# Hyena: signal spectra from even and odd times, a filter's sums on GpSimd, the inverse in two halves of frequencies; gating columns between the modulation's quarters

## The chip, the cores and the metric

The kernel runs on one core of a Trainium2 chip, as one program written out by hand for the five engines: TensorE (PE, with its weight loads PEld), VectorE (DVE), ScalarE (ACT), GpSimd (POOL) and SyncE (SP, which only issues transfers). The engines work in order, each on its own queue, and wait for one another by semaphores. The metric is the device time of one execution in microseconds.

## The reference, cut to what matters

One layer of a diffusion model on 256 latent tokens and 256 context tokens of width 2048, in fp32. The conditioning vector gives shifts and scales; the modulated tokens `h` go through one wide projection. From it come a gated DeltaNet branch (16 heads), a Hyena branch and gates; the branches are merged, normalised, and a retrieval network over 16384 experts (PEER) follows.

The change touches two places. The first is the projection's 64 gating columns (decay and beta of the DeltaNet): `ab = h @ w_in[:, OFF_AB:OFF_HY]`. The second is the Hyena branch:

```
filt = sin-network(positions) * exponential window        # 2 directions x 2 orders x 2048 channels
circ = concat(filt[:,0], 0, reversed filt[1:,1]);  F = rfft(circ)
long_conv(u, F, skip) = irfft(rfft(u, 2n) * F)[:n] + u * skip
y = x1 * long_conv(v, F[0]);  out = x2 * long_conv(y, F[1])
```

The kernel does the transforms as matmuls with tables of cosines and sines, at 256 odd half-frequencies.

## The kernel before

**The start.** 16 tiles of modulation weights (2 MB each, four ring places) come in by SyncE's queue. TensorE turns them, a quarter of four tiles at a time (`ada_rows`, L507), into a quarter of the shift and scale rows; `ada_turn` (L520) turns the rows into columns; VectorE's `modulate` (L1156) applies them to the four 128-row blocks of `hT` that belong to this quarter. With all four quarters modulated, 16 matmuls (L557 to L561) make the gating columns from `hT` and `w_ab`; VectorE copies them out (L1207, `abT`), eight small matmuls turn them, and the projection of `z` follows (`z_project`, L548). The weights `w_ab` are requested behind the last modulation tile (L384).

**The Hyena convolution.** 2048 channels in four blocks `n` of 512, and two orders `o`, give eight passes `c = 2n + o` of `convolve` (L714). The 256 times are stored even times first, odd times second, and the frequencies so that the second half mirrors the first: then a spectrum at the second half of the frequencies is the even part minus the odd part (with a sign for the sine), where the first half is their sum. The filter's spectrum is made this way already: TensorE computes the even and the odd part (L720, four matmuls, banks 4 to 7), ScalarE copies the odd part to `odds` (L1038), and VectorE adds and subtracts (`spectra`, L1432). The signal's spectrum is computed in full (L729): for each half `f` of the frequencies, and cosine and sine, two matmuls over the halves of the times, eight in all, into banks 0 to 3.

`products` (L1444) on VectorE multiplies signal and filter, twelve 128x512 operations, six a half, the signal read from PSUM. Then it computes the filter of the next pass (`fold`, L1412): TensorE has put the two directions into banks 4 to 7 (`filters`, L706); four multiplications by the window go to `t1` and `t2`, and five operations more make `fa` (sum, with the skip added in its first row) and `fb` (difference). `t1` and `t2` are also the scratch of the products. The inverse transform on TensorE (L742 for order 0, L749 for order 1) begins when all twelve products are there (L737), and VectorE multiplies its result by the gate `x1` or `x2` (L1468, L1474). The next pass's filter spectrum waits for `fil_used`, which the fold's last operation raises (L717).

Order is that of each engine's queue. TensorE in a pass: filter spectrum, signal spectrum, next filter's matmuls, inverse. VectorE: spectra, products, fold, gate products. SyncE waits for `fil_used` at every other pass to request the next block's filter weights, and behind the first of these it requests the inverses of the DeltaNet's first group.

GpSimd does no arithmetic in this kernel: it zeroes tiles and issues transfers. Around the convolution it zeroes `att` and `invs[0]` (L1833, L1835), requests the fourth record of the DeltaNet's first group (L1820), 16 small loads (L1828), and, as places come free, the other three records. The DeltaNet's recurrence on TensorE begins when all four are there and the last gate product is done.

Of the kernel before, what the change touches and what calls it, by code (L numbers as in the profile page):

```python
# [99 lines left out]
def build(nc, a, out):  # L100

    with ExitStack() as ctx:
# [137 lines left out]
        odds = area(HT0 + 13312, 2, N1)  # L240
# [122 lines left out]
        def _(sp):  # L363
# [11 lines left out]
            sp.dma_start(hT, a["xcT"]).then_inc(sem("x_in"), 16)  # L375
            with sp.Fori(1, 4) as i:
# [7 lines left out]
            sp.dma_start(w_ab, a["w_ab"]).then_inc(sem("wab_in"), 16)  # L384
# [115 lines left out]
        def _(pe):  # L500
# [27 lines left out]

            ada_rows(0)
            pe.wait_ge(sem("hyf_in"), 64)  # L530
            mm(bank[3][0:CH, 0:SEQ], fw1[0:33, :], zT[0:33, :], start=True, stop=True).then_inc(sem("hid_mm"), 1)
            for i in range(1, 4):
                ada_rows(i)
                if i == 1:
                    pe.wait_ge(sem("consts_in"), 16)
                ada_turn(i - 1)
# [3 lines left out]
            ada_turn(3)  # L540
            pe.wait_ge(sem("hid_done"), 3)
# [15 lines left out]
            pe.wait_ge(sem("wab_in"), 16)  # L557
            pe.wait_ge(sem("h_done"), 32)
            for k in range(KT):
                m = mm(bank[0][0:CH, :], w_ab[:, k, :], hT[:, k, :], start=(k == 0), stop=(k == KT - 1))  # L560
            m.then_inc(sem("abT_ready"), 1)  # L561
# [152 lines left out]
            def convolve(n, o, last):  # L714
# [22 lines left out]
                pe.wait_ge(sem("prod_done"), c * 12 + 13)  # L737
                if o == 0:
                    for t in range(2):
                        for e, (y, w) in enumerate(((Yr, "icos"), (Yi, "isin"))):  # L740
                            for f in range(2):
                                m = mm(bank[t][:, :], const(w)[:, f * SEQ + t * P:f * SEQ + (t + 1) * P], y[:, f, :],  # L742
                                       start=(e == 0 and f == 0), stop=(e == 1 and f == 1))
                        m.then_inc(sem("inv_ready"), 1)
                else:
                    for b in range(4):
# [1190 lines left out]
```

## Time and profile before

| | us |
|---|---|
| median of three runs (3560.97 to 3564.08) | 3562.02 |
| the profiled execution | 3562.67 |
| its span, first to last instruction | 3561.1 |
| TensorE busy | 2900.0 (81%) |
| VectorE busy | 2199.4 (62%) |
| GpSimd busy, most of it issuing transfers | 992.9 (28%) |
| ScalarE busy | 385.8 (11%) |

Times in the profile are microseconds from the span's start. L12 is line 12 of the kernel before. A matmul in fp32 appears as two instructions. TensorE's granted clock has two levels, 1.2 and 2.4 GHz; a stretch's clock is given as a share of the upper. A busy TensorE is not TensorE at its peak, as matmuls are pipelined and their ends are modelled. The idle time of an engine in front of an instruction stands in brackets, with what ended it.

### The profile page before, as it was taken

What the parts mean: (1) busy time and instruction counts of PE and PEld (TensorE: products, weight loads), DVE (VectorE), ACT (ScalarE), POOL (GpSimd) and SP (SyncE); (2) the same over time, 40 slices, a digit from 0 to 9 for tenths busy, and PEclk for the clock granted to TensorE, in tenths of its full rate; (3) what the DMA queues carried; (4) which work ended last, traced back from release to release, by engine and by line L of the source; (5) the groups of instructions that cost most, each with busy time, mean ns of one, the idle gap of its engine ahead of it and who ended that gap; (6) DMA issues with size and microseconds to landing.
All of it is one profiled execution on the core that took longest, in us unless ns stands there. A gap on an engine that the chain in (4) does not pass through costs nothing.

```text
span 3561.1 us, 31602 instructions
## 1 busy us (share of the span) xinstructions
PE 2900.0 (81%) x10567; PEld 1803.5 (51%) x10567; DVE 2199.4 (62%) x3317; ACT 385.8 (11%) x936; POOL 992.9 (28%) x752
## 2 busy tenths in 40 slices
PE   5899999999999999898999988855555555565555
PEld 1585555556888888445678835722222222222222
DVE  1235766777899212676730023887877878887875
ACT  0122222222100000002310001100000000000000
POOL 0000111111000000102200000566657666766653
PEclk7899999999999999999999999977777777777778
DMA  9335666666544443103334674999999999999997
GB/s 409 151 130 192 220 228 234 227 235 244 211 173 165 159 154 129 45 20 131 101 121 152 235 295 163 421 421 422 421 421 417 421 418 414 422 414 422 416 421 295
DMA packets 147890, 951.85 MB, mean 267 GB/s; under 512 B 35423, under 2 KB 35712, under 8 KB 38484
## 3 DMA queue, kind: packets, MB, share of 16 engines
q0 software_dynamic: 92384, 652.43, 45.4%
q1 hardware_dynamic: 55416, 298.30, 23.2%
q8 instruction: 47, 0.77, 0.1%
q14 instruction: 43, 0.35, 0.0%
HBM read 923.29 MB, written 27.36 MB: 267 GB/s over the span
## 4 chain that ended last, share of the span: by engine, by line
PE 55%; DMA 23%; DVE 11%; issue 6%; POOL 5%; ACT 0%; SPq 0%; DVEq 0%; POOLq 0%; ACTq 0%
PE bank L545 25%; PE bank L606 16%; DMA arena<-peer_v_in,arena 13%; DMA arena<-peer_u_in,arena 5%; POOL arena L1868 5%; PE bank L891 3%; DMA arena<-w_ada_in 3%; DVE arena L1704 2%; PE bank L854 2%; DMA arena<-w_out_in 2%; PE bank L802 1%; DVE arena L1539 1%; DVE arena L1725 1%; PE bank L749 1%; PE bank L742 1%
## 5 line engine op out<-in xcount | busy, mean ns | idle before, releaser
L891 PE MATMUL bank<-arena 128*128 128x512 f32 x992 | 714.4, 887 | 498.5 <-DMA arena<-peer_v_in,arena 498.5
L545 PE MATMUL bank<-arena 128*128 128x256 f32 x4608 | 1012.7, 382 | 8.5 <-issue 4.7
L545 PEld LDWEIGHTS bank<-arena 128*128 128x128 f32 x4608 | 878.5, 191 | 131.1 <-issue 6.8
L891 PEld LDWEIGHTS bank<-arena 128*128 128x128 f32 x992 | 275.4, 291 | 936.9 <-issue 936.9
L1704 DVE CUSTOM_DVE_ANT_0 arena<-arena 128x2048 f32<-128x2048 f32 x256 | 587.0, 2293 | 234.3 <-DMA arena<-peer_u_in,arena 211.5
L1868 POOL DMA_INDIRECT arena<-peer_u_in,arena x256 | 388.7, 1518 | 758.5 <-issue 534.9
L606 PE MATMUL bank<-arena 128*128 128x512 f32 (+1 forms) x1536 | 556.3, 522 | 0.0
L1868 POOL DMA_INDIRECT arena<-peer_v_in,arena x256 | 453.4, 1771 | 142.2 <-issue 74.3
L606 PEld LDWEIGHTS bank<-arena 128*128 128x128 f32 x1536 | 290.7, 190 | 258.8 <-issue 241.8
L1725 DVE SCALAR_TENSOR_TENSOR arena<-arena 128x2048 f32<-128x2048 f32 x130 | 305.7, 2351 | 41.8 <-DMA arena<-peer_v_in,arena 36.4
L1299 DVE CUSTOM_DVE_ANT_0 arena<-arena 128x2048 f32<-128x2048 f32 x64 | 146.6, 2290 | 137.1 <-DMA arena<-w_ada_in 137.1
L1782 POOL DMA_DIRECT2D arena<-w_ada_in x64 | 34.4, 538 | 615.4 <-DVE arena L1299 427.1
L1402 DVE TENSOR_SCALAR arena<-arena 128x256 f32<-128x256 f32 (+1 forms) x48 | 16.9, 352 | 205.2 <-PE bank L689 146.9
L854 PE MATMUL bank<-arena 128*128 128x512 f32 x256 | 114.7, 604 | 19.4 <-DMA arena<-w_out_in 18.2
L1374 DVE TENSOR_TENSOR arena<-arena 128x62 f32<-128x62 f32 (+30 forms) x124 | 106.6, 859 | 17.0 <-DMA arena<-beta_scr 12.7
L1377 DVE TENSOR_TENSOR arena<-arena 128x62 f32<-128x62 f32 (+30 forms) x124 | 106.6, 860 | 4.3
L1285 DVE SCALAR_TENSOR_TENSOR arena<-arena 128x256 f32<-128x256 f32 x192 | 91.7, 478 | 11.1 <-DVE arena L1283 4.3
L854 PEld LDWEIGHTS bank<-arena 128*128 128x128 f32 x256 | 48.1, 192 | 85.6 <-issue 69.2
L516 PE MATMUL bank<-arena 128*32 128x512 f32 x256 | 50.0, 925 | 45.4 <-DMA arena<-w_ada_in 45.4
L1833 POOL MEMSET arena<- 128x2048 f32 x1 | 1.8, 1805 | 281.8 <-DVE arena L1404 281.8
L1311 DVE RECIPROCAL arena<-arena 128x256 f32<-128x256 f32 (+1 forms) x32 | 79.3, 2520 | 0.2 <-DVE arena L1305 0.2
L1105 ACT ACTIVATE arena<-arena 128x16 f32<-128x16 f32 x16 | 3.5, 216 | 691.8 <-DVE arena L1704 691.8
(258 smaller groups left out, 2209.7 us busy)
## 6 DMA issues: line engine op xcount, KB each, us to landing
arena<-w_in_in SPq DMA_DIRECT2D x144, 1024.0 KB, 4.9
arena<-w_ada_in POOLq DMA_DIRECT2D x64, 1024.0 KB, 5.2
arena<-w_ada_in SPq DMA_DIRECT2D x16, 2048.0 KB, 17.2
arena<-w_branch_in SPq DMA_DIRECT2D x32, 1024.0 KB, 4.9
arena<-w_out_in SPq DMA_DIRECT2D x16, 2048.0 KB, 7.9
rec_scr<-arena POOLq DMA_DIRECT2D x16, 1024.0 KB, 4.5
arena<-rec_scr POOLq DMA_DIRECT2D x16, 1024.0 KB, 7.3
arena<-w_q_in SPq DMA_DIRECT2D x16, 1024.0 KB, 9.3
```

The lines of the kernel that those rows point to most:

```text
L545: m = mm(bank[b][:, 0:SEQ], wring[:, slot, k, :], src[:, k, 0:SEQ], start=(k == 0), stop=(k == KT - 1))
L606: m = mm(bank[t][:, 0:n], wring[:, t, k, :], hT[:, k, 0:n], start=(k == 0), stop=(k == KT - 1))
L854: m = mm(bank[4 + n % 2][:, :], gT[:, s * 8 + k, t * P:(t + 1) * P], wo_ring[:, s, k, :], start=(s == 0 and k == 0), stop=(s == 1 and k == 7))
L891: m = mm(bank[4 * t + j][:, :], diag[:, d % 8, :], ring[buffer[n]][:, j * N1:(j + 1) * N1], start=(d == 0 or d == last_pe[0] + 1), stop=(d ...
L1285: stt(a_lat, x, w(j), a_lat, ALU.mult, ALU.add).then_inc(sem("tap"), 1)
L1299: v.tensor_tensor_reduce(ada_junk, wring[:, 3].rearrange("p k n -> p (k n)"), cond_row, 1.0, 0.0, ALU.mult, ALU.add, ada_dot[:, e:e + 1]). ...
L1311: v.reciprocal(nrm[:, j, 0:n], nrm[:, j, 0:n]).then_inc(sem("recip"), 1)
L1374: tt(tmp, m_[:, j + 1:CH, j:j + 1].broadcast_to([P, rows, j]), m_[:, j:j + 1, 0:j].broadcast_to([P, rows, j]), ALU.mult).then_inc(sem("sol ...
L1377: tt(below, below, tmp, ALU.add).then_inc(sem("solve_step"), 1)
L1704: v.tensor_tensor_reduce(junk, ring[buffer[n]], h2[:, g // PH, :], 1.0, 0.0, ALU.mult, ALU.add, dots[:, g % 2, e:e + 1]).then_inc(sem("row ...
L1725: stt(y, ring[buffer[n]], c_, y, ALU.mult, ALU.add).then_inc(sem("row_dve"), 1)
L1868: pool.indirect_dma_start(ring[buffer[n]], None, a["peer_" + kind], bass.IndirectOffsetOnAxis(ap=idx[:, g // PH, at:at + 1].bitcast(U32), ...
```

## The change

The signal's spectrum is computed like the filter's: four matmuls for even and odd parts, the odd ones copied by ScalarE into the second halves of `ur` and `ui`, then sums and differences on VectorE (`halves`, which serves filter and signal). The copies go straight to the place of the second half; `odds` is gone, and `ui` takes the place that the fourth record had, so that its load moves behind the last products. The products read the signal from SBUF. The fold's last five operations go to GpSimd (`fold_sums`); the fourth record is not requested early any more. The inverse is done for the first half of the frequencies when its six products are there, and for the second behind it. The gating columns are accumulated in bank 5 a quarter at a time: quarter 0 behind the third quarter's tiles, quarter 1 behind the last tiles, quarters 2 and 3 behind the last turn; `w_ab` is requested ahead of the fifth modulation tile.

```diff
-        odds = area(HT0 + 13312, 2, N1)
+        ur = area(HT0 + 13312, 2, N1)
+        ui = area(HT0 + 14336, 2, N1)
...
             sp.dma_start(hT, a["xcT"]).then_inc(sem("x_in"), 16)
+            sp.dma_start(w_ab, a["w_ab"]).then_inc(sem("wab_in"), 16)
             with sp.Fori(1, 4) as i:
...
-            sp.dma_start(w_ab, a["w_ab"]).then_inc(sem("wab_in"), 16)
...
+            def gating_columns(i):
+
+                pe.wait_ge(sem("h_done"), 8 * i + 8)
+                if i == 0:
+                    pe.wait_ge(sem("wab_in"), 16)
+                for k in range(4 * i, 4 * i + 4):
+                    m = mm(bank[5][0:CH, :], w_ab[:, k, :], hT[:, k, :], start=(k == 0), stop=(k == KT - 1))
+                return m
+
             ada_rows(0)
...
                 ada_rows(i)
                 if i == 1:
                     pe.wait_ge(sem("consts_in"), 16)
+                if i > 1:
+                    gating_columns(i - 2)
                 ada_turn(i - 1)
...
             ada_turn(3)
+            gating_columns(2)
+            gating_columns(3).then_inc(sem("abT_ready"), 1)
             pe.wait_ge(sem("hid_done"), 3)
...
-            pe.wait_ge(sem("wab_in"), 16)
-            pe.wait_ge(sem("h_done"), 32)
-            for k in range(KT):
-                m = mm(bank[0][0:CH, :], w_ab[:, k, :], hT[:, k, :], start=(k == 0), stop=(k == KT - 1))
-            m.then_inc(sem("abT_ready"), 1)
             pe.wait_ge(sem("abT_copied"), 1)
...
                 pe.wait_ge(sem("inv_used"), n * 6 + (1 + 2 * o))
-                for f in range(2):
-                    for w, b in (("cos", 0), ("sin", 2)):
-                        for t in range(2):
-                            rhs = yb[:, t, :] if o else uv[:, t, bass.ds(n * N1, N1)]
-                            m = mm(bank[b + f][:, :], const(w)[:, t * SEQ + f * P:t * SEQ + (f + 1) * P], rhs,
-                                   start=(t == 0), stop=(t == 1))
+                for w, b in (("cos", 0), ("sin", 2)):
+                    for t in range(2):
+                        rhs = yb[:, t, :] if o else uv[:, t, bass.ds(n * N1, N1)]
+                        m = mm(bank[b + t][:, :], const(w)[:, t * SEQ:t * SEQ + P], rhs, start=True, stop=True)
                     m.then_inc(sem("sig_ready"), 1)
...
-                pe.wait_ge(sem("prod_done"), c * 12 + 13)
-                if o == 0:
-                    for t in range(2):
+                for f in range(2):
+                    pe.wait_ge(sem("prod_done"), c * 12 + (1 + 6 + 6 * f))
+                    for b in range(4 if o else 2):
                         for e, (y, w) in enumerate(((Yr, "icos"), (Yi, "isin"))):
...
+                            first, last_ = e == 0 and f == 0, e == 1 and f == 1
+                            if o:
                                 m = mm(bank[b][:, 0:SEQ], y[:, f, b * P:(b + 1) * P], const(w)[:, f * SEQ:(f + 1) * SEQ],
...
+                                       start=first, stop=last_)
+                            else:
+                                m = mm(bank[b][:, :], const(w)[:, f * SEQ + b * P:f * SEQ + (b + 1) * P], y[:, f, :],
+                                       start=first, stop=last_)
+                        if f:
+                            m.then_inc(sem("inv_ready"), 1)
...
                 for o in range(2):
-                    for i in range(2):
-                        act.wait_ge(sem("spec_ready"), n * 4 + (2 * o + i + 1))
-                        act.wait_ge(sem("spec_copied"), n * 8 + (1 + 4 * o))
-                        af(odds[:, i, :], bank[5 + 2 * i][:, :], ACT.Copy).then_inc(sem("odd_copied"), 1)
+                    act.wait_ge(sem("prod_done"), n * 24 + (12 * o + 1))
+                    for ready, b, parts in (("spec_ready", 5, (Fr, Fi)), ("sig_ready", 1, (ur, ui))):
+                        for i in range(2):
+                            act.wait_ge(sem(ready), n * 4 + (2 * o + i + 1))
+                            af(parts[i][:, 1, :], bank[b + 2 * i][:, :], ACT.Copy).then_inc(sem("odd_copied"), 1)
...
-                for t in range(2):
-                    dve.wait_ge(sem("fstep"), c * 6 + (2 * t + 2))
-                    tt(fa[:, t, :], t1[:, t, :], t2[:, t, :], ALU.add).then_inc(sem("fstep"), 1)
-                    if t == 0:
-                        dve.wait_ge(sem("fstep"), c * 6 + 5)
-                        tt(fa[0:1, 0, :], fa[0:1, 0, :], skipc[0:1, o, :], ALU.add)
-                    m = tt(fb[:, t, :], t1[:, t, :], t2[:, t, :], ALU.subtract)
-                m.then_inc(sem("fil_used"), 1)
...
+            def halves(c, at, parts, b, done):
+
+                for i, F in enumerate(parts):
+                    dve.wait_ge(sem("odd_copied"), c * 4 + (at + i + 1))
+                    even = bank[b + 2 * i][:, :]
+                    tt(F[:, 0, :], even, F[:, 1, :], ALU.add).then_inc(sem(done), 1)
                     if i == 0:
...
+                        tt(F[:, 1, :], even, F[:, 1, :], ALU.subtract).then_inc(sem(done), 1)
                     else:
...
+                        tt(F[:, 1, :], F[:, 1, :], even, ALU.subtract).then_inc(sem(done), 1)
...
-                spectra(n, o)
+                halves(c, 0, (Fr, Fi), 4, "spec_copied")
+                halves(c, 2, (ur, ui), 0, "sig_added")
                 for f in range(2):
-                    dve.wait_ge(sem("sig_ready"), c * 2 + (f + 1))
+                    dve.wait_ge(sem("sig_added"), c * 4 + 4)
                     dve.wait_ge(sem("spec_copied"), c * 4 + (1 + 4))
                     dve.wait_ge(sem("fil_used"), c + 2)
-                    ur, ui = bank[f][:, :], bank[2 + f][:, :]
+                    ur_, ui_ = ur[:, f, :], ui[:, f, :]
...
+            def fold_sums(c):
+
+                gt = nc.gpsimd.tensor_tensor
+                for t in range(2):
+                    pool.wait_ge(sem("fstep"), c * 4 + (2 * t + 2))
+                    m = gt(fa[:, t, :], t1[:, t, :], t2[:, t, :], ALU.add)
+                    if t == 0:
+                        m.then_inc(sem("fil_sum"), 1)
+                        pool.wait_ge(sem("fil_sum"), c + 1)
+                        gt(fa[0:1, 0, :], fa[0:1, 0, :], skipc[0:1, c % 2, :], ALU.add)
+                    m = gt(fb[:, t, :], t1[:, t, :], t2[:, t, :], ALU.subtract)
+                m.then_inc(sem("fil_used"), 1)
+
             pool.wait_ge(sem("hy_proj"), 4 + 48)
+            fold_sums(0)
             nc.gpsimd.memset(invs[0], 0.0).then_inc(sem("bd_zero"), 1)
-            rec_load(0, 3)
             pool.wait_ge(sem("bd_zero"), 1)
             att_load(0)
+            for c in range(1, 8):
+                fold_sums(c)
             pool.wait_ge(sem("fil_used"), 9)
...
             rec_load(0, 2)
+            pool.wait_ge(sem("prod_done"), 8 * 12 + 1)
+            rec_load(0, 3)
             pool.wait_ge(sem("inv_used"), 25)
```

## Rows read from the trace of the kernel before

**Rows 1.** The page, chain that ended last, share of the span by engine.

```profile
PE 55%; DMA 23%; DVE 11%; issue 6%; POOL 5%; ACT 0%; SPq 0%; DVEq 0%; POOLq 0%; ACTq 0%
```

**Rows 2.** Chain of waits in time: start, duration (us), what; the convolution.

```profile
1432.93 3.71 PE bank L711 x8
1442.39 6.50 PE bank L720 x8
...
1460.65 7.13 PE bank L742 x16
1467.79 3.43 PE bank L720 x8
...
1482.98 7.17 PE bank L749 x32
...
1505.34 8.83 PE bank L742 x16
...
1610.12 3.43 PE bank L720 x8
...
1625.11 8.87 PE bank L749 x32
```

**Rows 3.** Timeline, second pass, ScalarE and VectorE: start, duration (us), instruction, idle before.

```profile
1469.62 0.60 ACT L1038 ACTIVATE arena<-bank 128x512 f32<-128x512 f32 x1 [20.09 <-PE bank L720]
1470.25 0.69 DVE L1438 TENSOR_TENSOR arena<-bank,arena 128x512 f32<-128x512 f32 x1 [1.62 <-ACT arena L1038]
...
1474.88 0.69 DVE L1453 TENSOR_TENSOR arena<-bank,arena 128x512 f32<-128x512 f32 x1 [1.71 <-PE bank L729]
...
1476.20 0.69 DVE L1456 TENSOR_TENSOR arena<-arena 128x512 f32<-128x512 f32 x1
...
1478.25 0.69 DVE L1461 TENSOR_TENSOR arena<-arena 128x512 f32<-128x512 f32 x1
...
1482.23 0.69 DVE L1461 TENSOR_TENSOR arena<-arena 128x512 f32<-128x512 f32 x1
...
1483.77 0.74 DVE L1420 SCALAR_TENSOR_TENSOR arena<-bank,arena 128x512 f32<-128x512 f32 x1
...
1488.16 0.67 DVE L1429 TENSOR_TENSOR arena<-arena 128x512 f32<-128x512 f32 x1
```

**Rows 4.** Windows, third pass: stretch, busy by engine (instructions), granted clock, DMA, GB/s.

```profile
1489.77:1513.80 24.03, 22.58 (x50) 9.81 (x49) 17.12 (x28) 1.20 (x2) 0.00 (x0) 0.93 0.07 18
```

**Rows 5.** Chain of waits in time, the end of the start.

```profile
98.92 2.82 PE bank L516 x16
101.74 3.52 PE bank L525 x16
105.67 3.56 PE bank L525 x16
109.52 2.68 DVE arena L1168 x8
112.34 16.18 PE bank L560 x32
```

**Rows 6.** Windows, the first 84 us, and from the timeline a turn at 82.84.

```profile
0.00:84.00 84.00, 43.83 (x221) 12.17 (x221) 10.02 (x26) 1.93 (x3) 0.20 (x4) 0.74 0.97 409
82.84 1.95 PE L525 MATMUL bank<-arena 128*128 128x2 f32 x16
```

**Rows 7.** Timeline before the first pass: GpSimd's zeroing and VectorE's first fold.

```profile
1434.87 1.80 POOL L1833 MEMSET arena<- 128x2048 f32 x1 [281.78 <-DVE arena L1404]
1436.61 3.52 POOL L1835 MEMSET arena<- 128x4096 f32 x1
...
1437.28 0.74 DVE L1420 SCALAR_TENSOR_TENSOR arena<-bank,arena 128x512 f32<-128x512 f32 x1
...
1439.85 0.68 DVE L1428 TENSOR_TENSOR arena<-arena 1x512 f32<-1x512 f32 x1
```

**Rows 8.** Line L1820, the records' loads: from issue to landing.

```profile
DMA to landing us min/median/max: 5.1/7.3/14.5
```

More of the change, by code:

```diff
@@ L735, in convolve @@
                     filters(n + o, 1 - o)
-                pe.wait_ge(sem("prod_done"), c * 12 + 13)
-                if o == 0:
-                    for t in range(2):
+                for f in range(2):
+                    pe.wait_ge(sem("prod_done"), c * 12 + (1 + 6 + 6 * f))
+                    for b in range(4 if o else 2):
                         for e, (y, w) in enumerate(((Yr, "icos"), (Yi, "isin"))):
[L741 to L746, printed above, removed]
-                        for e, (y, w) in enumerate(((Yr, "icos"), (Yi, "isin"))):
-                            for f in range(2):
-                                m = mm(bank[b][:, 0:SEQ], y[:, f, b * P:(b + 1) * P], const(w)[:, f * SEQ:(f + 1) * SEQ],
-                                       start=(e == 0 and f == 0), stop=(e == 1 and f == 1))
-                        m.then_inc(sem("inv_ready"), 1)
+                            first, last_ = e == 0 and f == 0, e == 1 and f == 1
+                            if o:
+                                m = mm(bank[b][:, 0:SEQ], y[:, f, b * P:(b + 1) * P], const(w)[:, f * SEQ:(f + 1) * SEQ],
+                                       start=first, stop=last_)
[4 more added lines that the diff above has]
+                            m.then_inc(sem("inv_ready"), 1)
             filters(0, 0)
@@ L1206, in _ @@
             dve.wait_ge(sem("abT_ready"), 1)
-            v.tensor_copy(abT[0:CH, :], bank[0][0:CH, :]).then_inc(sem("abT_copied"), 1)
+            v.tensor_copy(abT[0:CH, :], bank[5][0:CH, :]).then_inc(sem("abT_copied"), 1)
             dve.wait_ge(sem("gating_mm"), 1)
@@ L1430, in fold @@
-                m.then_inc(sem("fil_used"), 1)
-            def spectra(n, o):
-                c = n * 2 + o
-                for i, (F, b) in enumerate(((Fr, 4), (Fi, 6))):
-                    dve.wait_ge(sem("odd_copied"), c * 2 + (i + 1))
-                    even = bank[b][:, :]
-                    tt(F[:, 0, :], even, odds[:, i, :], ALU.add).then_inc(sem("spec_copied"), 1)
+            def halves(c, at, parts, b, done):
[3 more added lines that the diff above has]
+                    tt(F[:, 0, :], even, F[:, 1, :], ALU.add).then_inc(sem(done), 1)
@@ L1439, in spectra @@
                     if i == 0:
-                        tt(F[:, 1, :], even, odds[:, i, :], ALU.subtract).then_inc(sem("spec_copied"), 1)
+                        tt(F[:, 1, :], even, F[:, 1, :], ALU.subtract).then_inc(sem(done), 1)
                     else:
-                        tt(F[:, 1, :], odds[:, i, :], even, ALU.subtract).then_inc(sem("spec_copied"), 1)
+                        tt(F[:, 1, :], F[:, 1, :], even, ALU.subtract).then_inc(sem(done), 1)
             def products(n, o, last):
@@ L1452, in products @@
                     done = lambda k: c * 12 + (6 * f + 1 + k)
-                    tt(t1[:, f, :], ur, Fr[:, f, :], ALU.mult).then_inc(sem("prod_done"), 1)
-                    tt(t2[:, f, :], ui, Fi[:, f, :], ALU.mult).then_inc(sem("prod_done"), 1)
+                    tt(t1[:, f, :], ur_, Fr[:, f, :], ALU.mult).then_inc(sem("prod_done"), 1)
+                    tt(t2[:, f, :], ui_, Fi[:, f, :], ALU.mult).then_inc(sem("prod_done"), 1)
                     dve.wait_ge(sem("prod_done"), done(2))
@@ L1457, in products @@
                     dve.wait_ge(sem("prod_done"), done(3))
-                    tt(t1[:, f, :], ur, Fi[:, f, :], ALU.mult).then_inc(sem("prod_done"), 1)
-                    tt(t2[:, f, :], ui, Fr[:, f, :], ALU.mult).then_inc(sem("prod_done"), 1)
+                    tt(t1[:, f, :], ur_, Fi[:, f, :], ALU.mult).then_inc(sem("prod_done"), 1)
+                    tt(t2[:, f, :], ui_, Fr[:, f, :], ALU.mult).then_inc(sem("prod_done"), 1)
                     dve.wait_ge(sem("prod_done"), done(5))
```

## The prediction

> **What bounds the kernel now.** I read the chain of waits by engine first: TensorE carries 55% of the span [rows 1], so an edit pays only where the chain runs through it. The change touches two stretches of that chain.
>
> The first is the Hyena convolution, eight passes one after another. From the first pass's first matmul at 1442.39 to the last pass's at 1610.12 are 167.7 us, 23.96 a pass, and from there to the end of the last inverse 23.86 [rows 2]. A pass has three links: matmuls (filter spectrum, then the first half of the signal spectrum), VectorE's twelve products, the inverse. The second pass shows them: start 1467.79, products from 1474.88 to 1482.92, inverse from 1482.98 to 1490.15 [rows 2, 3], a cycle of 22.36. VectorE's fold for the next filter ends at 1488.83, 1.3 us before the inverse, so it is not on the chain.
>
> The clock belongs to it. The sixteen matmul instructions (two per fp32 matmul) of the inverse take 7.13 in one pass and 8.83 in another; the stretch with the 8.83 was granted 0.93 on average, between the levels 1.2 and 2.4 GHz [rows 2, 4]. The first spectrum, after TensorE had stood from 1436.6 for want of the filter, took 6.50 against 3.43 [rows 2]. So a pause costs 1.7 to 3.1 us after it.
>
> The second stretch is the start: the last modulation tile is used up at 101.74, two turns follow, the last modulation on VectorE, and only then the gating columns, 16.18 us to 128.52 [rows 5]. The transfers run at 409 GB/s with 97% of the DMA engines' time in the first 84 us [rows 6].
>
> **Part 1, signal spectra from even and odd times.** Before, four outputs took two matmuls each, 16 instructions; now four matmuls, 8 instructions, and sums and differences on VectorE. It takes 3.43 us of TensorE out of a pass, but this was hidden: products could begin after the first eight of the sixteen, and now they need all eight new ones, the same moment. From a standing start sixteen instructions take 7.13 [rows 2]; ScalarE's copy of the last odd part then takes 0.63 to the VectorE instruction behind it (1469.62 to 1470.25), and that part's sum and difference 1.32, read from two operations and the dependent one behind them (1474.88 to 1476.20) [rows 3]. Only the last part's count on the chain: the first three parts are copied and added while TensorE is still at work. With 0.07 for semaphores, the products begin 9.15 after the start S of a pass (7.09 before). They read SBUF instead of PSUM now; L1456, SBUF alone, and L1453, from PSUM, both take 0.69, so that is nothing. Twelve take 8.04: the first half is ready at S+13.2, the second at S+17.2.
>
> **Part 2, the inverse in two halves.** The first half's eight instructions run from S+13.2 to S+16.7, under the products of the second; the other half from S+17.2 to S+20.7. Against 7.17 behind all products this saves 3.6 us, less the 2.06 of part 1: a TensorE-bound pass would be 20.7 instead of 22.4.
>
> **Part 3, a filter's sums on GpSimd.** Here the pass gets a new end. The next spectrum waits for the fold (fil_used), and the fold can't begin before the products, since VectorE runs in order and t1 and t2 are shared. Its first two multiplications are done 1.59 after the last product (1482.92 to 1484.51) [rows 3]: S+18.8. Then five 128x512 operations run one behind the other on GpSimd: sum, skip row, difference, sum, difference. The skip row has one partition but as many columns; on VectorE it took 0.68 like the others [rows 7], so I count it full. VectorE is relieved of five operations, but its own time isn't the bound in this place.
>
> No row shows a two-input operation on GpSimd. Its memsets took 1.80 and 3.52 for 2048 and 4096 elements a partition [rows 7]: 0.84 ns an element, 0.08 us fixed. One stream of 512 is 0.51, two 0.94, three, two reads and a write in turn, 1.37. These are the ends; below one stream it can't be. I take 1.16, with the write half hidden. The Trainium skill (GPSIMD Engine Reference, Performance versus the Vector engine) gives 4497 ns for a two-input add of 2048 elements, as two operands share one read port; by a quarter of it, an estimate, an operation is 1.12 and the total 1.6 us lower than mine. No run here shows it.
>
> Five are 5.8, with 0.2 for semaphores and wake-up: the next pass starts at S+24.8. TensorE has been free since S+20.7, and what was 1.3 us of slack is 4.1 of waiting. In front of it stands nothing but the wait, so everything behind on TensorE's queue slips. Such a pause precedes the very matmuls that begin the chain, so I add 1.7 a pass, the smaller of the losses above: cycle 26.5. (It may also be 0, or 2.9 as for the first spectrum.) The gap while the products run, S+10.3 to S+13.2, may slow the first inverse half too, but the inverse has 4 us to spare now. Filter weights for the next block are requested at the start of a pass and needed 6.9 us later; a late one falls into the same gap.
>
> Seven cycles: 7 x 26.5 = 185.5, against 167.7: **+17.8**. The first filter: two products are ready at 1438.02 [rows 7]; plus 0.1, 5.8 and 0.1 is 1444.0 against 1442.39: **+1.6**. Behind it on GpSimd's queue stand the zeroing of the inverse tiles (3.52) and 16 small loads; the second fold is due only some 20 us later, so they delay nothing. Last pass: the load of the fourth record waits for the last product (its place is now ui's). Products end at S+18.9 with the slow start; with 0.1 for issue and landing 5.1 at least, 7.3 in the median when four run together [rows 8], I take 5.5 for one alone: S+24.5. The second half inverse and its four products on VectorE end before, near S+23.7. Before it was 23.86 + 0.5 = 24.4: **+0.1**. The convolution costs +19.5.
>
> **Part 4, gating columns between quarters.** 32 instructions, 0.43 each at the upper level, 8 a quarter, 3.43. Quarter 0 goes under the wait for the last quarter's tiles, free. But its weights now go ahead of twelve tiles: 512 KB at 409 GB/s [rows 6] puts the end of the last tile from 101.74 to 103.0. Then quarter 1, 3.43 to 6.8, mostly at the upper level since tiles precede it, 3.8; a turn 1.95 to 3.52 [rows 5, 6], 2.2; 0.4 between them; the last turn 3.5; and quarters 2 and 3, 6.9 plus 2.1 for a slow beginning (L560 lost 2.4). The last modulation, 2.68, lies under quarter 2, and the z weights, 4 MB behind the tiles and 1.2 MB of rows, land by about 116. End at 121.9 instead of 128.52: **-6.6**; best 117.6 (-10.9), worst 126.6 (-1.9). What follows hangs on this by semaphores, so it carries to the end.
>
> **Sum.** +19.5 - 6.6 = +12.9. The profiled execution took 3562.67 (span 3561.1), 0.65 over the median of 3562.02, so I name **3575**.
>
> **Rivals.** *The clock holds* (23%): no slow start behind the wait. Cycle 24.8: +5.9, +1.6, last pass -1.5, start -6.6: -0.6, so 3562. For it: several pauses of about 1.5 us cost nothing (the 7.13 pass). Against: this pause is longer, and the first spectrum paid.
>
> *GpSimd adds are quick* (13%), the other side: at one stream, 0.51, the sums take 2.6, the cycle with a slow start is 23.3, so -4.6, first filter -1.6, start -6.6: 3549. Each 0.1 us an operation is 4 us in all, so the balance is even at 0.84, and under 0.66 a measurement would show a gain; at VectorE's 0.69 it gives 3556. For it: memset streams that fast. Against: two operands and a result have to move.
>
> *GpSimd at its upper end with a slow clock* (12%): 1.37 and 2.9 make 28.8 a cycle: +33.9, +2.7, +1.3, -6.6: 3594.
>
> The forecast has the other 52%. About 7 us (0.2%) is what a measurement of this kernel tells from no change. Faster 13%, same 23%, slower 64%. The range takes in most of the first rival and most of the way to the last: 3557 to 3592.
>
> **What would show it.** GpSimd rows for the sums: 1.16 each, five in a chain. In the chain of waits, the spectrum's matmuls released by GpSimd, not following the inverse; TensorE idle about 4 us ahead of them, first instructions at twice the duration. Products from S+9.2, second inverse half 3.5 us behind the last product, convolution near 211 us instead of 192. At the start, abT's copy near 122. The forecast is wrong if TensorE goes from inverse to spectrum without waiting, if a sum takes under 0.84, or if the start gains over 11.

## The result, and the profile after

The changed kernel takes 3576.74 us (median of six runs, 3575.75 to 3580.02), the kernel before 3564.49 in six runs (3560.97 to 3565.39): a ratio of 1.0037, 95% interval 1.0027 to 1.0048. It is slower by 12 us, where +12.9 was forecast. The profiled execution took 3576.71, its span 3575.1: 14.0 more than the span before.

The chain by engine (page of the kernel after) answers to [rows 1]: GpSimd has gone from 5% to 7%, TensorE from 55% to 53%.

```profile
PE 53%; DMA 22%; DVE 11%; POOL 7%; issue 6%; ACT 0%; DVEq 0%; SPq 0%; POOLq 0%; ACTq 0%
```

The chain of waits of the kernel after (start, duration in us, what): first the end of the start, which answers to [rows 5]; then the turn from the second pass to the third, two spectra further on, and the end of the last pass, which answer to [rows 2]. L517 is `ada_rows`, L526 a turn, L536 the gating columns, L559 the projection of `z`; L729 is the filter's spectrum, L737 the signal's, L750 an inverse, L1459 a product, L1426 the fold, L1837 to L1842 its sums, L807 the DeltaNet's first matmuls.

```profile
100.34 3.28 PE bank L517 x16
103.61 3.58 PE bank L536 x8
...
109.49 3.14 PE bank L526 x16
112.63 9.10 PE bank L536 x16
...
121.75 0.69 DVE arena L1213
...
1464.73 5.40 PE bank L729 x8
1470.13 3.45 PE bank L737 x8
1473.60 0.60 ACT arena L1044
...
1483.09 0.70 DVE arena L1459
...
1484.63 0.75 DVE arena L1426
...
1485.45 1.28 POOL arena L1837
...
1486.81 1.26 POOL arena L1841
1488.06 1.23 POOL arena L1842
1489.29 1.22 POOL arena L1837
1490.51 1.23 POOL arena L1842
...
1491.78 5.40 PE bank L729 x8
...
1518.73 3.70 PE bank L729 x8
...
1624.44 3.70 PE bank L729 x8
...
1637.69 9.56 PE bank L750 x32
1647.28 0.43 DVE arena L1472
1647.76 1.16 PE bank L807 x8
```

`abT` is copied at 121.75, and the projection of `z` begins at 123.78 instead of 130.49. Each pass ends in five GpSimd operations, with no TensorE in it between the signal's spectrum and the next filter's: the inverse is no longer on the chain, except in the last pass. After the wait the spectrum's eight instructions take 5.40, not the 3.70 of a quick one.

The waits that ended last on TensorE, 1436 to 1650, kernel after (engine, line, waited for: us in total, times, longest): 

```profile
PE bank L729 <- POOL arena L1842: 22.6, 8, 7.8
PE bank L750 <- DVE arena L1459: 14.7, 4, 6.1
PE bank L753 <- DVE arena L1459: 11.3, 4, 2.9
PE bank L807 <- DVE arena L1472: 0.5, 1, 0.5
```

All eight spectra were released by GpSimd's last sum, and all eight inverses by VectorE's products: 7.8 before the first spectrum, 2.1 in the mean before the other seven.

A cycle runs from the start of one filter's spectrum to the start of the next. It begins slowly when the eight instructions of that spectrum take 5 us or more, quickly when they take 3.70 or less. Windows of the kernel after (columns as in [rows 4]): a cycle with a slow start, one with a quick start, and the seven cycles together. They answer to [rows 4].

```profile
1464.73:1491.78 27.05, 22.22 (x56) 13.03 (x56) 17.25 (x28) 2.39 (x4) 6.20 (x5) 0.81 0.33 78
1518.73:1544.08 25.35, 19.43 (x57) 11.65 (x57) 17.15 (x28) 2.39 (x4) 6.19 (x5) 0.92 0.15 42
1437.84:1624.44 186.60, 152.01 (x329) 73.90 (x329) 119.35 (x188) 16.72 (x28) 56.26 (x52) 0.83 0.10 26
```

Seven cycles take 186.6, 26.66 each (23.96 before); the granted clock over them is 0.83. Six of the seven began slowly (5.11 to 5.40 for the filter's spectrum), one quickly (3.70).

From the start of the last pass to the DeltaNet's first matmuls are 23.3 instead of 24.4. Those matmuls begin 13.27 later than before: 18.9 for seven cycles, 2.2 for the first filter, less 6.7 at the start and 1.1 in the last pass. The other 0.7 of the span lies behind.

### The profile page after: what moved, and what is told of

Same layout as the page of the kernel before. It is cut to its first block, busy times and chain, and to the rows that moved or that the text cites. A ratio compares the mean times of both kernels' runs of the same rounds, so it can differ in the third digit from the quotient of the medians.

```text
span 3575.1 us, 31518 instructions
## 1 busy us (share of the span) xinstructions
PE 2889.2 (81%) x10503; PEld 1796.6 (50%) x10503; DVE 2196.6 (61%) x3309; ACT 396.6 (11%) x952; POOL 1052.8 (29%) x792
## 3 DMA queue, kind: packets, MB, share of 16 engines
q1 hardware_dynamic: 55416, 298.30, 23.2%
## 4 chain that ended last, share of the span: by engine, by line
PE 53%; DMA 22%; DVE 11%; POOL 7%; issue 6%; ACT 0%; DVEq 0%; SPq 0%; POOLq 0%; ACTq 0%
PE bank L559 25%; PE bank L615 15%; DMA arena<-peer_v_in,arena 13%; POOL arena L1883 5%; DMA arena<-peer_u_in,arena 5%; PE bank L896 3%; DMA arena<-w_ada_in 3%; DVE arena L1702 2%; PE bank L859 2%; DMA arena<-w_out_in 2%; PE bank L807 1%; DVE arena L1723 1%; PE bank L729 1%; DVE arena L1537 1%; PE bank L737 1%
## 5 line engine op out<-in xcount | busy, mean ns | idle before, releaser
L559 PE MATMUL bank<-arena 128*128 128x256 f32 x4608 | 1012.6, 381 | 8.6 <-issue 4.8
L559 PEld LDWEIGHTS bank<-arena 128*128 128x128 f32 x4608 | 878.6, 191 | 131.1 <-issue 6.8
L1883 POOL DMA_INDIRECT arena<-peer_u_in,arena x256 | 401.6, 1569 | 748.6 <-issue 527.8
L1380 DVE TENSOR_TENSOR arena<-arena 128x62 f32<-128x62 f32 (+30 forms) x124 | 106.6, 860 | 17.1 <-DMA arena<-beta_scr 12.8
L517 PE MATMUL bank<-arena 128*32 128x512 f32 x256 | 47.6, 885 | 46.0 <-DMA arena<-w_ada_in 46.0
```

The source lines that it names most:

```text
L559: m = mm(bank[b][:, 0:SEQ], wring[:, slot, k, :], src[:, k, 0:SEQ], start=(k == 0), stop=(k == KT - 1))
L1380: tt(tmp, m_[:, j + 1:CH, j:j + 1].broadcast_to([P, rows, j]), m_[:, j:j + 1, 0:j].broadcast_to([P, rows, j]), ALU.mult).then_inc(sem("sol ...
L1883: pool.indirect_dma_start(ring[buffer[n]], None, a["peer_" + kind], bass.IndirectOffsetOnAxis(ap=idx[:, g // PH, at:at + 1].bitcast(U32), ...
```

## The experiments

The theory: each pass now ends in the chain of sums on GpSimd, and the pause that it makes on TensorE lowers the clock of the matmuls behind it. The rivals: the wait alone costs and the clock nothing; the even and odd spectra cost as much; the inverse in halves, begun behind a pause, does harm. Every kernel was compared with the kernel before (3563.88, 3563.97 and 3562.62 in the three comparisons); ratios are to it, with 95% intervals. "Less than after" and "more than after" are differences of two medians, 3576.74 being the one. The kernel before itself came out between 3562.6 and 3564.5, so such a difference is good to about 2 us.

**The five sums back on VectorE**, at the end of its fold as before the change, all else as changed.

```diff
+                for t in range(2):
+                    dve.wait_ge(sem("fstep"), c * 6 + (2 * t + 2))
+                    tt(fa[:, t, :], t1[:, t, :], t2[:, t, :], ALU.add).then_inc(sem("fstep"), 1)
...
-            fold_sums(0)
...
-            for c in range(1, 8):
-                fold_sums(c)
```

> The changed kernel with the fold's five sums back on VectorE; all else as changed. Theory A (a pass ends at the five sums on GpSimd): the fold is done 5.9 us behind the last product instead of about 8.0 (1.6 to two products, 0.1, five at 1.22 and 0.14 for a wait), so a pass takes 24.6 instead of 26.66 and the whole some 8 x 2.1 = 17 us less, near 3560; less still, 3553, if the shorter pause also spares the slow start of some passes. Theory B (the slow starts of TensorE and the later products of the even-odd spectra are the cost, whoever does the sums): within 4 us of the changed kernel, 3573 to 3580.

Measured: 3553.48 (3550.85 to 3557.82), ratio 0.9971 (0.9961 to 0.9981); 23 less than after. The chain of waits of this kernel around one turn:

```profile
1501.99 0.70 DVE arena L1467
...
1507.83 0.67 DVE arena L1435
1508.54 3.70 PE bank L729 x8
```

The fold ends 5.8 behind the last product (1502.69 to 1508.50) instead of 7.95 (1483.79 to 1491.74), and the spectrum behind it is quick, as in all passes here but the first. So the sums on GpSimd cost 23 us. In the seven cycles, 165.3 instead of 186.6, it is 21.3: 14 for the longer chain (without its slow start a cycle takes 25.25 in the mean in the kernel after, 23.2 here) and 7 for slow starts (9.8 over 3.70 in the kernel after, 2.8 here for the first).

**One sum more on GpSimd**, a difference into a place that nothing reads.

```diff
                     m = gt(fb[:, t, :], t1[:, t, :], t2[:, t, :], ALU.subtract)
+                m = gt(area(HT0 + 15360, N1), t1[:, 1, :], t2[:, 1, :], ALU.subtract)
                 m.then_inc(sem("fil_used"), 1)
```

> The changed kernel with a sixth sum on GpSimd in each fold (the last difference once more, into a free place). Theory A: it stands at the end of the chain, +1.22 us in each of eight folds, +9.8 us, near 3586.5; the pause of TensorE ahead of the spectrum grows by the same. Theory B (TensorE or VectorE ends the pass, GpSimd runs beside them): 0 to 2 us more.

Measured: 3593.52 (3592.29 to 3594.14), ratio 1.0081 (1.0065 to 1.0098); 17 more than after, and more than expected. The chain of waits of this kernel, the end of a pass:

```profile
1493.13 1.22 POOL arena L1842
1494.35 1.23 POOL arena L1843
1495.62 6.58 PE bank L729 x8
```

The operation itself is 1.22, on the chain in full. The seven cycles take 28.56 each, 1.9 more; the other 0.7 goes with slower starts, 5.09 to 6.58 in all eight passes. The longer pause cost more than its length here.

**The gating columns alone**, put into the kernel before: `gating_columns`, the place of `w_ab`'s load and `abT`'s bank as in the change, nothing else.

> The kernel before with the gating columns between the quarters as the only change. The sum's fourth term alone: z's projection starts 6.7 us earlier, as in the changed kernel, and what follows hangs on it, so 6.7 us less than the kernel before, near 3557.5. Rival: what is gained at the start is lost later against a transfer that does not come earlier (the modulation's second part, the retrieval's rows): 0 to 3 us less.

Measured: 3558.46 (3555.21 to 3562.49), ratio 0.9985 (0.9975 to 0.9994): 5.4 less. Its trace has the DeltaNet's start 5.5 earlier (1628.98 against 1634.49). The projection of `z` begins 6.45 earlier (124.04); one inverse of 10.23 in this trace, where that of the kernel before took 7.17, takes part of it back. The rest reaches the end.

**The sums shared**: `fa` with the skip row on VectorE, `fb`'s two differences on GpSimd at the same time; the spectrum waits for both.

```diff
+                    m = tt(fa[:, t, :], t1[:, t, :], t2[:, t, :], ALU.add)
+                    m.then_inc(sem("fil_sum"), 1)
+                    if t == 0:
+                        dve.wait_ge(sem("fil_sum"), c * 2 + 1)
+                        tt(fa[0:1, 0, :], fa[0:1, 0, :], skipc[0:1, o, :], ALU.add)
...
-                    m = gt(fa[:, t, :], t1[:, t, :], t2[:, t, :], ALU.add)
```

> The changed kernel with the fold's sums divided: fa (two sums and the skip row) on VectorE, fb (two differences) on GpSimd, side by side. Theory A with both engines free of one another: both are done about 4.6 us behind the last product, a pass takes 23.3, 8 x 3.4 = 27 us less than the changed kernel, near 3550; a sum on VectorE stays at 0.67 and on GpSimd at 1.25. Rival: VectorE's sums of two tiles in SBUF and GpSimd's reads hold each other up; served one after the other the five take 4.5 us from the last multiplication on, the fold ends near 7 us, a pass takes 25.5, 9 us less, near 3568, and the sums' rows are drawn out to 1.5 us and more. The Trainium skill (SBUF — State Buffer) states such an exclusion for a VectorE instruction with two SBUF inputs against a GpSimd instruction that reads SBUF.

Measured: 3553.46 (3551.46 to 3555.95), ratio 0.9972 (0.996 to 0.9983): no better than all five on VectorE, though two operations are off its queue. The time is near that of two free engines (3550), but neither account came true: the fold ends 5.65 behind the last product, between 4.6 and 7, and in two of the seven cycles the slow inverse, not the fold, ends the pass. The timeline of this kernel at the end of a fold (start, duration, instruction, idle before):

```profile
1502.72 2.94 POOL L1846 TENSOR_TENSOR arena<-arena 128x512 f32<-128x512 f32 x2 [20.12 <-DVE arena L1428]
1503.16 0.68 DVE L1430 TENSOR_TENSOR arena<-bank,arena 128x512 f32<-128x512 f32 x1
1503.76 0.79 DVE L1434 TENSOR_TENSOR arena<-arena 128x512 f32<-128x512 f32 x1
1504.58 1.63 DVE L1438 TENSOR_TENSOR arena<-arena 1x512 f32<-1x512 f32 x1
1506.14 0.67 DVE L1434 TENSOR_TENSOR arena<-arena 128x512 f32<-128x512 f32 x1
```

The two engines hold each other up: the skip row takes 1.63 on VectorE while GpSimd works, and 0.68 alone [rows 7]; the two differences on GpSimd take 2.94, where a pair in a row takes 2.45 (1489.29 to 1491.74 in the kernel after); up to 0.14 of the difference may be the second one's wait for the fourth multiplication. The multiplication that reads PSUM and one SBUF operand keeps its 0.68. That is what the Trainium skill (SBUF — State Buffer, Who interferes with whom) states: a VectorE instruction with two SBUF inputs contends with a GpSimd instruction that reads SBUF, one with a single SBUF input doesn't. The rows agree.

**Matmuls that nothing reads**, put into TensorE's pauses: three before the first half of the inverse, five before each spectrum. The filling starts before the awaited semaphore is raised, so it can end a little late.

```diff
+                pe.wait_ge(sem("fstep"), c * 4 + 4)
+                for k in range(5):
+                    mm(bank[4][:, :], const("ident"), const("cos"), start=True, stop=True)
                 pe.wait_ge(sem("fil_used"), c + 2)
...
+                pe.wait_ge(sem("sig_added"), c * 4 + 4)
+                for k in range(3):
+                    mm(bank[0][:, :], const("ident"), const("cos"), start=True, stop=True)
                 for f in range(2):
```

> The changed kernel with matmuls that nothing reads put into TensorE's two pauses: three ahead of the first inverse half, five ahead of the spectrum once the fold's multiplications have freed the bank. They ask whether the slow start behind the pause is a term of its own. Theory A with the clock as an own term (five of eight spectra at 5.1 to 5.4 us instead of 3.6 to 3.7): all eight at 3.7, passes at 25.3 like the two quick ones, 9 to 10 us less than the changed kernel, near 3567; the sums on GpSimd still end the pass. Rival: the slow start does not hang on the pause just before it, or costs nothing as the sums end the pass anyway: within 2 us of 3576.7.

Measured: 3563.98 (3561.82 to 3567.42), ratio 1.0003 (0.9994 to 1.0013); 12.8 less than after. Windows of this kernel, six of its cycles (columns as above), and from its timeline the DeltaNet's start:

```profile
1462.00:1613.50 151.50, 148.47 (x385) 71.32 (x384) 101.41 (x162) 14.33 (x24) 37.13 (x31) 1.00 0.11 28
```

```profile
1640.31 1.13 PE L813 MATMUL bank<-arena 128*128 128x128 f32 x8 [1.81 <-DMA arena<-rec_scr]
```

The clock is 1.00 with the same sums on GpSimd; all first spectra take 3.43 to 3.64, and seven cycles 176.8 (25.3 each) instead of 186.6. So the clock's term is real, and a term of its own: 9.8 in the cycles, as much as the slow starts lost. Both pauses are filled here, so this run doesn't tell on which of them the loss hangs. At the DeltaNet's start, for which the fourth record is now the last, 7.5 is left: the first spectrum comes 3.2 later (1441.02 against 1437.84; its fillers stand in front of it, and 1.3 of it was there before them), and the last pass is 0.8 shorter. The other 4 to 5 us of the gain came behind the convolution, where this edit changes nothing (3.8 in the two traces); why is left open.

**The full signal spectra again**, with the sums on GpSimd and the inverse in halves: eight matmuls instead of four, ScalarE copying only the second half of the frequencies to SBUF, the fourth record requested early.

```diff
-                        m = mm(bank[b + t][:, :], const(w)[:, t * SEQ:t * SEQ + P], rhs, start=True, stop=True)
...
+                            m = mm(bank[b + f][:, :], const(w)[:, t * SEQ + f * P:t * SEQ + (f + 1) * P], rhs,
+                                   start=(t == 0), stop=(t == 1))
...
-                halves(c, 2, (ur, ui), 0, "sig_added")
...
+                    ur_, ui_ = (u1[:, 0, :], u1[:, 1, :]) if f else (bank[0][:, :], bank[2][:, :])
```

> The changed kernel with the signal's spectrum computed in full again (eight matmuls; the products of the first half of the frequencies read PSUM as before, ScalarE copies the second half's two tiles to SBUF so that the inverse's first half can write their banks). Sums stay on GpSimd. By the prediction's part 1 the products start 7.1 us behind the spectrum's start instead of 9.15 and end near 15.9 (the second half waits for the copies) instead of 17.2, so a pass is 1.4 us shorter, 24.0 at the upper clock level; eight passes 11 us, and up to 6 more where TensorE, busier by 3.4 us a pass, keeps its level: 3560 to 3566. Rival: the even-odd spectra cost nothing, as TensorE does less: 3575 or more.

Measured: 3559.32 (3554.81 to 3561.06), ratio 0.9984 (0.9975 to 0.9994); 17.4 less than after. A quick cycle is 23.7 to 23.8 instead of 25.35, and three of the seven begin slowly (5.28 to 6.74). The seven take 172.4. Four matmuls are dearer here than eight: the copy, sums and differences that they bring stand in front of the products. A quick cycle loses 1.6 by them, the slow starts about 0.5 a cycle more, and the last pass 3.2 (20.1 here, 23.3 in the kernel after).

Two of these runs part the pauses that the fillers filled together. From TensorE's timeline, first two lines of the kernel with all sums on VectorE, then two of this one:

```profile
1498.76 8.83 PE L753 MATMUL bank<-arena 128*128 128x512 f32 x16 [2.85 <-DVE arena L1467]
1508.54 3.70 PE L729 MATMUL bank<-arena 128*128 128x512 f32 x8 [0.95 <-DVE arena L1435]
```

```profile
1559.37 6.74 PE L728 MATMUL bank<-arena 128*128 128x512 f32 x8 [2.81 <-POOL arena L1848]
1611.35 3.70 PE L728 MATMUL bank<-arena 128*128 128x512 f32 x8 [2.71 <-POOL arena L1848]
```

With the sums on VectorE, TensorE pauses for 2.7 to 2.9 ahead of the inverse in the seven cycles, as in the kernel after, but for at most 1.3 ahead of the spectra behind it: the inverses take 8.6 to 9.9, and these spectra are quick. With the full spectra there is no pause ahead of the inverse in the seven cycles, and the one ahead of the spectrum is 2.7 to 2.9, longer than the 2.1 of the kernel after: five of the seven spectra behind it are quick, two slow. In the kernel after, with both pauses, five of seven are slow. So the slow starts hang on the pair: on the pause that GpSimd's sums make, and on the one that the even and odd spectra leave ahead of the inverse (the full spectra also give TensorE 3.4 us more work in a pass, which these runs don't separate from the pause). Why one pause of 2.8 is followed by a quick start and the next by a slow one stays open.

**The inverse in halves alone**, put into the kernel before (with the copies of the run above, since the products of the second half must not hold the banks that the inverse writes).

```diff
-                pe.wait_ge(sem("prod_done"), c * 12 + 13)
+                pe.wait_ge(sem("odd_copied"), c * 4 + 4)
+                for f in range(2):
+                    pe.wait_ge(sem("prod_done"), c * 12 + (1 + 6 + 6 * f))
...
                     for i in range(2):
...
+                        af(u1[:, i, :], bank[1 + 2 * i][:, :], ACT.Copy).then_inc(sem("odd_copied"), 1)
```

> The kernel before with the inverse in two halves as the only change (with it ScalarE's copies: the odd filter parts straight into their places, and the second half of the signal's spectrum from PSUM to SBUF). The fold is on VectorE, so it ends the pass: products end 15.9 behind the spectrum's start, the fold 5.9 later, a pass of 21.9 against 23.96, with TensorE idle for 1.3 instead of 1.5 us ahead of the spectrum: 12 to 16 us less than the kernel before, 3548 to 3552. Rival: the inverse's end was hidden by the fold all along, or the slow starts eat the 2 us: within 4 us of 3564.

Measured: 3544.1 (3538.85 to 3544.4), ratio 0.9941 (0.9924 to 0.9958): 20 less than before. This is more than expected, but about 2.7 of the 20 lies ahead of the convolution, where the kernels are alike. The seven cycles take 155.3 instead of 167.7, which is 12.4 less, and the last pass 20.1 instead of 24.4. All cycles but the first are quick: 21.8 each (130.7 for six), with a granted clock of 1.00. Two inverses of the kernel before and one of this kernel, from TensorE's timeline:

```profile
1460.65 7.13 PE L742 MATMUL bank<-arena 128*128 128x512 f32 x16 [1.46 <-DVE arena L1461]
1505.34 8.83 PE L742 MATMUL bank<-arena 128*128 128x512 f32 x16 [1.45 <-DVE arena L1461]
```

```profile
1456.45 7.03 PE L747 MATMUL bank<-arena 128*128 128x512 f32 x16
```

Most of the 12.4 is clock. In the kernel before TensorE pauses for 1.3 to 1.5 ahead of each of the seven inverses; two of them take 7.13 and 7.17, five 8.83 to 8.86. In halves the inverse follows the matmuls in front of it without a pause, and all seven take 7.03 to 7.07: five times 1.7 is 8.5. The overlap itself is worth 0.6 a cycle (22.36, the quick cycle of the kernel before, against 21.8), since the fold on VectorE ends the pass then.

**Halves and gating columns together**, the kernel before with these two edits and no other.

> The kernel before with the inverse in two halves and the gating columns between the quarters, that is the changed kernel without the even-odd spectra and without sums on GpSimd. If the terms add: 12 to 16 us from the convolution and 5.5 to 6.7 from the start, 3542 to 3546, below both kernels. Rival: not additive, one of the two alone, 3550 or more.

Measured: 3538.51 (3536.34 to 3541.07), ratio 0.993 (0.9914 to 0.9947): 25 less than before, 38 less than after. It lies below the range expected, as the halves alone did, and the two gains add (20 and 5.4). The chain of waits of this kernel, one pass:

```profile
1481.84 3.70 PE bank L728 x8
1485.54 6.88 PE bank L737 x16
...
1492.94 0.60 ACT arena L1048
...
1502.83 0.62 DVE arena L1439
...
1503.49 3.70 PE bank L728 x8
```

The chain goes through TensorE's two spectra, ScalarE's copy, and VectorE's products and fold: the inverse is off it. The pauses of 0.7 to 1.2 ahead of the spectra left the granted clock at 1.00 in the six cycles from 1459.72.

**The same with `fb` on GpSimd**, to see whether a shared fold pays where the fold ends the pass.

> The best version so far (the kernel before with the inverse in two halves and the gating columns between the quarters, 3538.5) with the fold's two differences on GpSimd beside VectorE's sums. Where both were used in the changed kernel the skip row on VectorE was drawn out from 0.68 to 1.63 us and the two differences to 2.94 together, and the fold ended 5.6 us behind the last product against 5.8 with all on VectorE. If the two engines hold each other up here too, 0 to 2 us less: 3536 to 3539. If not, 1.2 us less in each of eight folds, as far as TensorE (20.6 a pass) allows: 3529 to 3532.

Measured: 3538.81 (3537.48 to 3540.18), ratio 0.9935 (0.9918 to 0.9951): no gain in the median. In the traces the seven cycles take 153.3 instead of 155.2. The skip row beside GpSimd takes 1.63 here too, and the fold ends 5.65 behind the last product instead of 5.8.

**The changed kernel with its inverse begun only behind all twelve products**, halves otherwise kept.

```diff
-                    pe.wait_ge(sem("prod_done"), c * 12 + (1 + 6 + 6 * f))
+                    pe.wait_ge(sem("prod_done"), c * 12 + 13)
```

> The changed kernel with the inverse begun only when all twelve products are there, as before. Theory A (the sums on GpSimd end a pass, some 8 us behind the last product): the inverse, 7.2 us at the upper level and up to 10 after a pause, ends at about the same moment, so the halves save little in this kernel: within 4 us of 3576.7 in the passes, and 2 to 3 us more in the last one, which no sums follow. Rival: the halves shorten a pass by their 3.4 us of matmuls: 3595 to 3605 without them.

Measured: 3583.53 (3582.1 to 3585.89), ratio 1.0058 (1.0042 to 1.0075); 6.8 more than after. The timeline of this kernel:

```profile
1484.39 9.91 PE L750 MATMUL bank<-arena 128*128 128x256 f32 x32 [6.84 <-DVE arena L1459]
1494.14 3.60 PE L729 MATMUL bank<-arena 128*128 128x512 f32 x8
```

After a pause of 6.84 the inverse runs slowly, 9.91, and ends behind the sums; the spectrum then follows it with no wait, and quickly. The loss has only changed its place: the seven cycles take 27.2 each (1438.32 to 1628.77) instead of 26.66, and the last pass 26.9 instead of 23.3. So halving the inverse is worth about 7 here, and 17 to 20 in the kernel before, because here the sums end right behind it.

The parts can be set down along one path, with the medians of these runs: the kernel before 3563.9; halves and gating 3538.5 (-25); with even and odd spectra 3553.5 (+15); with the sums on GpSimd 3576.7 (+23).

## Why the prediction was right

*The new end of a pass: right.* The spectra are released by GpSimd, five in a chain. The quick cycle, from 1518.73, says how well the formula did: products 9.3 after the start (9.15 forecast), the first two fold multiplications done at 18.95 (18.8), sums 6.4 with their waits (6.0), cycle 25.35 (24.8). With the slow starts taken off, the seven are 25.25 in the mean.

*The duration of a sum: near, a little low.* 1.16 was taken between 0.51 and 1.37. Lines on GpSimd in the kernel after (busy us, mean ns | idle before):

```profile
L1837 POOL TENSOR_TENSOR arena<-arena 128x512 f32<-128x512 f32 x16 | 20.2, 1260 | 131.2 <-DVE arena L1426 131.2
L1842 POOL TENSOR_TENSOR arena<-arena 128x512 f32<-128x512 f32 x16 | 20.1, 1254 | 0.0
L1841 POOL TENSOR_TENSOR arena<-arena 1x512 f32<-1x512 f32 x8 | 10.0, 1256 | 0.6
```

It is 1.25 to 1.26, and 1.22 from one start to the next; the skip row of one partition costs the same, as counted. The wait for `fil_sum` adds 0.14 between the first two (1485.45 to 1486.81). A quarter of the time in the Trainium skill (GPSIMD Engine Reference, Performance versus the Vector engine), an estimate, is 1.12 and was low by 0.1: the figure there is for 2048 elements, and a part that does not shrink with the size would explain it, which no run here separates.

*The slow start: right in kind, a little high, and only in part for the reason given.* 1.7 was added to every cycle; six of seven paid 1.4 to 1.7, 1.41 in the mean. The fillers took the clock's loss away and left the sums where they were, so the first rival, that the clock holds, falls by a run and not by argument. But the forecast laid the loss to one pause, that ahead of the spectrum. In the run with full spectra such a pause alone, 2.7 to 2.9, made two of seven starts slow, 0.7 a cycle in the mean; the pause ahead of the inverse has its part in the 1.41, and that this came near 1.7 is partly luck. The rival's support was misread too: two inverses took 7.13 and 7.17 behind a pause of 1.46, but five others took 8.83 to 8.86 behind the same pause. The 2.9 for the first spectrum is 3.07 by its own row (6.50 against 3.43), which changes only the upper rival. The forecast had TensorE idle for 4 us before the spectrum; it was 2.1. The rest of the spare time went to the inverse: the forecast had said that the gap ahead of its first half might slow it and that it had 4 us to spare. After 2.86 of pause the 32 instructions took until 1489.81, as the timeline after shows.

```profile
1479.85 9.96 PE L750 MATMUL bank<-arena 128*128 128x256 f32 x32 [2.86 <-DVE arena L1459]
```

This cost the cycles nothing, but it shows in the last pass.

*Seven cycles:* 26.66 against 26.5, +18.9 against +17.8. The chain taken too short, most of it in the sums, and the clock's loss taken too high nearly cancel: +0.45 and -0.3 a cycle.

*The first filter:* +2.2 against +1.6; 0.4 is the sums' longer chain.

*The last pass:* -1.05 against +0.1. It began quickly, so 1.7 of the forecast's 24.5 fell away. What came last was not the fourth record but the gate product (L1472) behind an inverse that took 9.56 after a pause of 6.12; that gave 0.5 back. The record's term itself was well priced: in the kernel with fillers, where the record does come last, 5.57 us pass from the last product to the DeltaNet's start (1634.74 to 1640.31), where 5.6 was taken.

*The start:* -6.7 against -6.6, with `abT` at 121.75 against 121.9. The parts hold as well: the tiles end at 103.61 (103.0), quarter 1 takes 3.58 (3.8), the turns 1.89 and 3.14 (2.2 and 3.5), the last two quarters 9.10 (9.0). Alone it moved the median by 5.4, and its interval (0.06% to 0.25%, 2 to 9 us) holds both.

*Parts 1 and 2* were priced together, 3.6 saved and 2.06 paid in a pass that TensorE bounds, with that pass hidden by the sums. The runs part them. Even and odd spectra cost 15 (with VectorE's sums) to 17 (with GpSimd's). That is near 2.06 in eight passes (16.5), but it is made up otherwise: 1.4 to 1.6 a quick cycle, some 3 in the last pass, the rest slow starts. Of the 3.6 that the halves were to save in a pass, 0.6 was left in the kernel before, as the fold ends the pass there; that they gave 17 in its convolution is for the most part the clock that a pause ahead of the inverse had cost, a term that the forecast didn't have. In the changed kernel 7 is left.

The other side, quick GpSimd adds, was excluded by the duration: 1.22 where it needed under 0.84. The upper rival fell on both counts, 1.37 against 1.22 and 2.9 against 1.4.

*The total:* by the traces the terms missed by +1.1 (cycles), +0.6 (first filter), -1.15 (last pass) and -0.1 (start), which nearly cancel. The new end of a pass and its price were foreseen; that the total came within 2 us of 3575 is in part luck.

## What to carry to other kernels

An operation moved to another engine is paid at that engine's price wherever the move makes it the last thing that the next stage waits for; read where the stage ends before counting what an engine is relieved of. When an edit opens a pause on TensorE, add what the matmuls behind it lose in clock, look at the other pauses of the same cycle, and test that term on its own with matmuls that nothing reads. Take a change of several parts apart: here two of four were worth 25 us, and the other two cost 38.

## What the runs showed of the hardware that was not expected

A pause of 1.46 on TensorE was followed by an inverse of 7.13 in one pass and of 8.83 in another; without the pause all seven took 7.03 to 7.07. Matmuls that nothing reads, put into pauses of 2.1 and 2.9, raised the granted clock of the seven cycles from 0.83 to 1.00 and made them 9.8 us shorter. A VectorE operation with two SBUF operands was drawn out from 0.68 to 1.63 beside a GpSimd sum, so that a fold shared by both engines took 5.65 where VectorE alone took 5.8. And one operation more on GpSimd, 1.22 long, cost 1.9 a cycle, since the spectra behind the longer pause took 5.09 to 6.58.
